# Weight slots of a two-layer decoder trunk: four in place of five

### Which function is being tuned?

```python
for i in range(DEPTH):                       # D_MODEL 1024, SEQ 2048, D_FF 2816
    z = rmsnorm(x, norm_mix_gain[i]) @ w_in[i]          # 1024 x 3072
    y = concatenate([rglru(z), hgrn2(z), shortconv(z)])  # each with a head norm
    x = x + y @ w_out[i]                                # 1024 x 1024
    x = x + conv_ffn(rmsnorm(x, norm_ffn_gain[i]), ffn_w_up[i], ffn_conv_w[i], ffn_w_down[i])
    gate = sigmoid(x @ ple_w_gate[i])                   # 1024 x 1024
    x = x + gate * (p[i] @ ple_w_proj[i])               # 256 x 1024
return rmsnorm(x, final_norm_gain)
```

### What was edited?

The ring has four slots in place of five. The order of the loads, their sizes and everything else stay; group q now goes to slot q mod 4, and its load waits for the reads of group q - 4.

```diff
 STREAM = [(t // NT, g, stage, t) for stage, t, s in ORDER if stage in "MF"
           for g in (M_WEIGHTS if stage == "M" else F_WEIGHTS)[s]]
-NW = 5
+NW = 4
```

### What did one profiled run look like?

One profiled execution on the slowest core, in us unless ns is written; L12 is line 12 of the kernel. 1 busy time (PEld: TensorE's weight loads), 2 busy tenths in 40 slices (PEclk: granted clock), 3 DMA queues, 4 the chain that ended last, 5 costly groups with the idle time before them and its releaser, 6 DMA issues.

```text
span 2108.0 us, 32948 instructions; the slowest of 8 cores (2075.1 to 2108.0 us)
## 1 busy us (share of the span) xinstructions
PE 1740.0 (83%) x9008; PEld 779.3 (37%) x9008; DVE 1407.2 (67%) x2367; ACT 1078.0 (51%) x2176; POOL 257.9 (12%) x486
## 2 busy tenths in 40 slices
PE   1747998889969897889969897889978889687796
PEld 0323443334434443334424353334333344332232
DVE  1273678657884788657885688647776578857743
ACT  2463545536545555546546555636555465444522
POOL 0100111111111111111101111111111111110010
PEclk9958888999989999999989999999989999898887
DMA  8805885789849895679849795789857889496775
GB/s 191 154 1 84 127 125 77 109 122 148 130 67 145 126 152 87 100 128 152 131 69 151 118 149 88 104 129 146 147 88 117 127 129 161 69 142 90 128 103 102
DMA packets 80066, 248.58 MB, mean 118 GB/s; under 512 B 8464, under 2 KB 11152, under 8 KB 79888
## 3 DMA queue, kind: packets, MB, share of 16 engines
q0 software_dynamic: 70432, 229.01, 72.2%
q1 hardware_dynamic: 9456, 17.44, 3.0%
HBM read 467.02 MB, written 8.39 MB: 226 GB/s over the span
## 4 chain that ended last, share of the span: by engine, by line
PE 59%; DVE 21%; issue 9%; ACT 7%; DMA 3%; DVEq 1%; SPq 0%; ACTq 0%; POOLq 0%
PE ps_accF L293 36%; PE ps_accM L293 21%; DVE sb_fbuf L795 9%; DVE sb_hyF L795 2%; ACT sb_fbuf L533 2%; DVE sb_rU L795 2%; DVE sb_fbuf L799 2%; DMA sb_wbf<-w 2%; ACT L533 2%; PE ps_po L293 2%; DVE sb_fbuf L885 1%; DMA sb_x_res<-x 1%; DVE sb_tmF L792 1%; ACT sb_hyF L533 1%; DVE sb_hyM L795 1%
## 5 line engine op out<-in xcount | busy, mean ns | idle before, releaser
L293 PE MATMUL ps_accF<-sb_hyF,sb_wbf 128*128 128x512 bf16 x3328 | 777.5, 394 | 70.5 <-DVE sb_hyF L795 45.5
L795 DVE SCALAR_TENSOR_TENSOR sb_fbuf<-sb_fbuf,sb_par 128x512 bf16<-128x512 bf16 x704 | 528.9, 751 | 74.8 <-DVE sb_fbuf L795 1.4
L293 PEld LDWEIGHTS ps_accF<-sb_hyF,sb_wbf 128*128 128x128 bf16 x3328 | 332.2, 101 | 503.4 <-issue 190.5
L1064 POOL DMA_DIRECT2D sb_wbf<-w x472 | 250.8, 533 | 1806.1 <-PE ps_accF L293 1296.3
L293 PE MATMUL ps_accM<-sb_hyM,sb_wbf 128*128 128x512 bf16 x1856 | 427.7, 387 | 17.7 <-DVE sb_hyM L795 16.0
L293 PE MATMUL ps_accF<-sb_a_buf,sb_wbf 128*128 128x512 bf16 x1408 | 359.3, 412 | 8.0 <-DVE sb_a_buf L792 4.5
L533 ACT ACTIVATE sb_fbuf<-ps_accF 128x512 bf16<-128x512 f32 x352 | 207.7, 590 | 194.6 <-PE ps_accF L293 193.4
L293 PEld LDWEIGHTS ps_accM<-sb_hyM,sb_wbf 128*128 128x128 bf16 x1856 | 183.9, 99 | 246.3 <-issue 51.8
L533 ACT ACTIVATE sb_fbuf<-sb_fbuf 128x512 bf16<-128x512 bf16 (+1 forms) x192 | 131.0, 682 | 175.3 <-DVE sb_fbuf L795 173.5
L293 PEld LDWEIGHTS ps_accF<-sb_a_buf,sb_wbf 128*128 128x128 bf16 x1408 | 143.2, 104 | 196.2 <-issue 85.0
L799 DVE TENSOR_SCALAR sb_fbuf<-sb_fbuf,sb_par 128x512 bf16<-128x512 bf16 x352 | 122.8, 349 | 106.4 <-ACT sb_fbuf L533 105.0
(11 more groups left out here) (123 smaller groups left out, 1356.8 us busy)
## 6 DMA issues: line engine op xcount, KB each, us to landing
sb_wbf<-w POOLq DMA_DIRECT2D x344, 512.0 KB, 7.5
sb_wbf<-w POOLq DMA_DIRECT2D x128, 352.0 KB, 6.3
out<-sb_x_res SPq DMA_DIRECT2D x32, 256.0 KB, 11.1
sb_x_res<-x SPq DMA_DIRECT2D x3, 2048.0 KB, 17.3
sb_x_res<-x SPq DMA_DIRECT2D x8, 256.0 KB, 24.1
sb_pT<-p POOLq DMA_DIRECT2D x8, 256.0 KB, 12.1
sb_wgt<-w_gates POOLq DMA_DIRECT2D x2, 192.0 KB, 7.3
sb_smask<-cst SPq DMA_DIRECT2D x1, 256.0 KB, 3.7
```

What stands on the lines that cost most here:

```text
L293: return e.matmul(out, lhsT, rhs, start=start, stop=stop, skip_group_check=skip)
L795: return e.scalar_tensor_tensor(out=out, in0=in0, scalar=scalar, in1=in1, op0=op0, op1=op1)
L1064: e.dma_start(out=wbf[sl][:, 0:n], in_=src).then_inc(s_wld[sl], 16)
```

### What were the times without the change?

| | |
|---|---|
| time, median | 2105.82 us |
| the profiled execution, its own time | 2109.06 us |
| its span, slowest of 8 cores (others from 2075.1) | 2108.0 us |
| TensorE matmul busy | 1740.0 us, 83% |
| VectorE busy | 1407.2 us, 67% |
| ScalarE busy | 1078.0 us, 51% |
| GpSimd busy | 257.9 us, 12% |
| DMA queue of the weights | 229.01 MB, 72.2% of the 16 engines' span |
| chain that ended last | TensorE 59%, VectorE 21%, issue 9%, ScalarE 7%, DMA 3% |
| TensorE's waits for a weight load | 2.5 us, 4 times |
| weight loads, issue to landing, median | 7.5 us (344 of 512 KB), 6.3 us (128 of 352 KB) |

### Did it help?

Run time went up by 1.4%.

| | five slots | four slots |
|---|---|---|
| time, median | 2107.55 us | 2133.68 us |
| ratio, 95% interval | | 1.0135 [1.0108, 1.0163] |
| span of the profiled execution, slowest core | 2108.0 us | 2129.0 us |
| TensorE matmul busy | 1740.0 us | 1740.4 us |
| TensorE's waits for a weight load, slowest core | 2.5 us, 4 times | 22.6 us, 22 times |

Four slots are slower by 1.35%. The ratio leaves out executions in which one die's cores took over 1% longer at a lower granted clock than the other die's, among them the profiled one with four slots (0.914 on cores 4 to 7, 0.927 on cores 0 to 3), so that it stands for about 28 us where the medians are 26 us apart.

What follows compares the result with a forecast made beforehand. The prediction took the path to run through TensorE, with waits for weight loads behind the down-projection unhidden: 2106 us plus 3 us in each of 8 feed-forward tiles (24 us) gave 2130 us, range 2107 to 2163.

Steps and rivals of the forecast that it cites:

- about 10.5 us in place of 14.0: All loads: time from issue to use, three groups ahead with four slots, four with five, at 3.5 us a group.
- Where it was placed: Mixer output, gate projection and first input groups: DMA full, loads take 11.6 us, so this stretch breaks the budget.
- The term of 3 us a tile: Behind the down-projection: third output group moves into the burst, about 3.4 us more queue, less slack; 3 us a tile.
- The test against 10.5 us: Stretch behind the down-projection: landings of 11.6 us fit within 14.0 us but not within 10.5, so TensorE waits.
- a lower clock behind waits: Case of a larger loss: waits also lower the granted clock, 2150 to 2170 us; slower by over 2% had 0.25.
- No wait in the up-projection: Up-projection: loads land 6.6 us after issue, within 10.5 us with 4 us to spare, so no wait expected.
- The down-projection's pairs: Down-projection: slots freed in pairs, 352 KB loads land in under 6 us against over 6; at most a few tenths per pair.
- The sum: Whole kernel: 3 us a tile over 8 feed-forward tiles, 24 us, unhidden because the path runs through TensorE.
- The argument for no change: Rival: burst loads land sooner with fewer in flight, 11.6 us falls below 10.5, time stays 2107 us; no separate chance given.

### Why was the prediction right, and where its sum was off?

**The main cause.** The measured loss of 1.35%, about 28 us (26 us between the medians), comes from how early a weight load may be issued: three groups ahead of its use in place of four, by the forecast's estimate about 10.5 us in place of 14.0. With five slots kept and only this distance cut to three groups everywhere, the kernel took 1.0152 [1.0127, 1.0177] of the time of five slots, and TensorE waited 21.9 us a core for loads against 20.5 with four slots and 3.4 with five.

**Where it was placed.** The prediction put the loss behind the down-projection, in the stretch of output projection, gate projection and first input groups, where the DMA engines are full. Right for the larger part: with five slots and the shorter distance for these groups alone the ratio was 1.0101 [1.0083, 1.0119], two thirds of the loss. The trace's 174 GB/s in that stretch counts bfloat16 bytes in SBUF; the weights are read as float32, so 348 GB/s are read from HBM. The Trainium skill's page "DMA: Bandwidth & Descriptors" (section Specifications) gives a limit of about 358 GB/s from HBM to a core. The trace comes within 3% of it.

**The term of 3 us a tile.** The third output group was to be issued later, in the burst of loads, and a full queue was to have one more group ahead of all that follows. Two runs bear this out. With four slots and only the 256 KB load of the embedding tile taken out of the full queue, the gate projection's waits went from 2.7 us to 0, and the ratio to 1.0100. With four slots and the halves of the down-projection's pairs freed singly, so that slots come free earlier, the output groups' waits went from 2.0 us to 0, and the ratio to 1.0051. With both edits four slots took 1.0021 [0.9986, 1.0056]. The size was 2.4 us in the four tiles where nothing else acts, close to 3.

**The test against 10.5 us.** The forecast compared landings of 11.6 us with a distance of 10.5 us. Both were off: landings in that stretch fell to 8.3 us, which by this test would have meant no wait, and several loads had far less than 10.5 us. Slots of the down-projection come free in pairs, so the third output group went from 13.6 us between issue and use to 7.4 on the slowest cores, not from 14.0 to 10.5. That the two errors left the size right is partly luck.

**The rest of a tile's loss.** Of the 2.4 us a tile, 1.2 us is more wait. Most of the rest is TensorE's own time for the same matmuls, 207.1 us a tile with five slots and 208.1 with four, mean of the cores over these four tiles. In one tile on one core such a wait is followed by a lower granted clock: after 1.96 us, 16 matmuls took 5.30 us, where the same 16 took 3.62 us at full clock with five slots, and all later work moved with them. The timeline with four slots:

```profile
1396.76 5.30 PE L293 MATMUL ps_accM<-sb_hyM,sb_wbf 128*128 128x512 bf16 x16 [1.96 <-DMA sb_wbf<-w]
```

and the same 16 matmuls with five:

```profile
1392.33 3.62 PE L293 MATMUL ps_accM<-sb_hyM,sb_wbf 128*128 128x512 bf16 x16
```

Busy us of these stretches (the granted clock is the third column from the end), first with four slots, then with five:

```profile
1396.70:1402.70 6.00, 5.94 (x20) 2.41 (x21) 0.69 (x1) 1.10 (x2) 0.00 (x0) 0.72 0.72 141
```

```profile
1392.30:1395.80 3.50, 3.50 (x18) 1.57 (x17) 2.60 (x4) 0.68 (x2) 0.40 (x1) 1.00 1.07 160
```

0.72 is a mean of the two levels, 2.4 GHz (1.00) and 1.2 GHz. The tile had 2.6 us of waits and was 4.8 us longer. The forecast named a lower clock behind waits as a way to 2150 us and more; it is there, but small. How much of the 1.0 us in all tiles is clock isn't shown.

**No wait in the up-projection.** This step failed for two tiles. It was read from a tile without output stores, where it held (6.6 us to landing and no waits, with either ring). In the last layer the finished tiles' stores run beside the up-projection, loads on one core land after 9.1 us, and TensorE waited 4.3 us a core (0.9 with five slots). Without the stores of three tiles that was 0, and the ratio 1.0083 [1.0062, 1.0105]. The Trainium skill's page "DMA: Bandwidth & Descriptors" (section Queues, rings and completion order) has each DMA engine take turns between the queues that have work. Longer landings of the one queue while the other works agree with that.

**The down-projection's pairs.** The step was: 352 KB loads land in under 6 us and a pair takes more than 6 us, so no more than a few tenths are lost. Where the mixers' chain is woven in, that held, with no wait in any down-projection with four slots. In the last tile the down-projection runs alone, at 4.9 us a pair, and two loads that are issued when a pair ends aren't there when the next pair ends: 4.0 us of waits, 0.4 once halves were freed singly. The last tile grew by 4.4 us, about its 4.8 us more of waits; two cores that ran it with five slots at a granted clock of 0.84, where the others had 0.92 to 0.94, are left out of this.

**The sum.** 8 x 3 us were forecast, 24 us. Compared on cores at the same granted clock, and in their mean, 23 us were measured, but made up otherwise: about 10.6 us in the five tiles without stores (15 forecast for them), 10 in the two with stores (6 forecast), 4.4 in the last tile (3 forecast), and 2.4 us that the start gained, which the forecast hadn't. So the total is right partly because errors cancel. The time is the slowest core's, and it rose by about 28 us. The argument for no change, that the burst's loads land sooner when fewer are in flight, was half true: 11.6 us fell to 8.3, yet the waits stayed. The median time to landing says nothing of the loads that are late because they were issued late.

### What carries over to other kernels?

A ring's depth is worth the time from a load's issue to its use. That time is to be read load by load and compared with the landing time, in the fullest stretch and at every place where slots come free late or in groups. In the steady state this kernel wouldn't have told four slots from five, and one estimate of 10.5 us for all loads hid some that had 7.4. Before paying for a slot, look at what frees slots and at what else is issued in the burst: freeing halves singly and moving one 256 KB load gave back all that the fifth slot was worth, to within the interval [0.9986, 1.0056]. What they would give to a ring of five wasn't tried. On 8 cores the slowest sets the time, so waits that fall differently on each core can cost more than their mean: with the shorter distance behind the down-projection alone, the cores' spans rose by 13 us in the mean and the slowest by 20.

### What did the runs show that had not been expected?

- A shorter ring made the start faster by 2.4 us (198.2 against 200.6 us to the first feed-forward tile, and 197.8 with five slots and the short distance everywhere; 200.6 with five slots and the short distance only behind the down-projection). The loads of the first input tile land sooner, 20.6 us after issue in place of 24.1; that fewer weight loads compete with them fits, but no run took only the fifth load away.
- GpSimd issues one load about 2.6 us later than usual, at the same place with either ring. Usual is about 0.5 us after the group in its slot was read; on cores 0 and 7, with either ring, four other loads go out 0.9 to 1.8 us later than that, and this delay is the longest. With four slots the third gate group ends near 1386.9 us (two thirds through the 48 matmuls of the first row), and the load into its slot goes out at 1390.15:

```profile
1379.96 10.52 PE L293 MATMUL ps_accF<-sb_hyF,sb_wbf 128*128 128x512 bf16 x48 [0.39 <-ACT sb_a_buf L533]
...
1384.12 0.53 POOL L1064 DMA_DIRECT2D sb_wbf<-w  x1 [3.48 <-PE ps_accF L293]
1390.15 0.53 POOL L1064 DMA_DIRECT2D sb_wbf<-w  x1 [5.50 <-issue]
1391.04 0.53 POOL L1064 DMA_DIRECT2D sb_wbf<-w  x1 [0.36 <-issue]
```

  With five slots that load still landed in time; with four it is the 1.96 us wait shown above, and it is what the first inputs still wait for when halves are freed singly and the embedding tile is loaded early. The profile names nothing that GpSimd waited for there, and the cause stays open.
